# Two slots and not three for the table tiles of the dense products, and a fourth slot for the gather ring

## The edit

The constant `ROWS` (2) takes the place of the 3 slots of the table tiles: they pass through the slots at `zt_f` and `zn(0, D)`. The first slot, `misc`, goes to the gather ring as its fourth slot, free for it once the turned dots are done (`turn_ok`). So the ring turns over 4, 6 and 7 slots instead of 3, 5 and 7, in the same three ranges of gathers; its last former slot, `coef_slot(1, 1)`, drops out. Both first tiles wait for `built` (before, the first waited for `turn_ok` alone), a tile's load waits for the products two tiles back instead of three, and the last 2 tiles instead of 3 are multiplied bank by bank.

```diff
--- before.py
+++ after.py
@@ -106,6 +106,7 @@
 NQ = 4
 EARLY = 13
 VR_0 = 6
+ROWS = 2
 DOTS_FIRST = 10
 STEP0 = (0, PH, 2 * PH)
 
@@ -339,16 +340,16 @@
 
         def row_slot(i):
 
-            return (misc[:, :], zt_f[:, 0:D], zn(0, D))[i % 3]
-
-        R3_SLOTS = (bg(8 * D, D), bg(9 * D, D), zn(D, D), coef_slot(0, 0), coef_slot(1, 0), coef_slot(0, 1), coef_slot(1, 1))
+            return (zt_f[:, 0:D], zn(0, D))[i % ROWS]
+
+        R3_SLOTS = (bg(8 * D, D), bg(9 * D, D), zn(D, D), misc[:, :], coef_slot(0, 0), coef_slot(1, 0), coef_slot(0, 1))
         R3 = 2 * TOPK * PH
-        r3_turns = [i % 3 if i < 64 else (i - 64) % 5 if i < 124 else (i - 124) % 7 for i in range(R3)]
+        r3_turns = [i % 4 if i < 64 else (i - 64) % 6 if i < 124 else (i - 124) % 7 for i in range(R3)]
         acc_3, h_3 = ac(A1 + D, D), ac(A1 + 2 * D, D)
         x1_end, gate_end, gain_end = (coef_slot(0, 2), coef_slot(0, 3), coef_slot(0, 4)), coef_slot(1, 2), coef_slot(1, 3)
         y_end = (coef_slot(0, 5), coef_slot(1, 4))
         END_AT = 100
-        ROWS_WHOLE = P - 3
+        ROWS_WHOLE = P - ROWS
         LAST_V = R3 - TOPK
         SUMMED = range(LAST_V + 2, LAST_V + TOPK - 1, 2)
         diags = zt_f[:, 0:len(SUMMED) * P].rearrange("p (k n) -> p k n", n=P)
@@ -417,7 +418,7 @@
         hot_ok, hot_a, built, c_ok = sem("hot_ok"), sem("hot_a"), sem("built"), sem("c_ok")
         hot_part = sem("hot_part")
         turn_mul, turn_ok = sem("turn_mul"), sem("turn_ok")
-        row_in, row_done = [sem(f"row_in{i}") for i in range(3)], sem("row_done")
+        row_in, row_done = [sem(f"row_in{i}") for i in range(ROWS)], sem("row_done")
         r3_free = sem("r3_free")
         late_in = ring_in + v_in[:LR - RING]
         r3_in = ring_in + v_in[LR - RING:]
@@ -816,11 +817,11 @@
             for i in range(4):
                 sp.wait_ge(grp[2]["sc_st"][i], 16 * (GROUP[2] + grp[2]["before"]))
             for i in range(P):
-                if i < 3:
-                    (lambda: sp.wait_ge(turn_ok, STEPS_U), lambda: sp.wait_ge(built, PAIR * HOTS), lambda: sp.wait_ge(built, PAIR * HOTS))[i]()
+                if i < ROWS:
+                    sp.wait_ge(built, PAIR * HOTS)
                 else:
-                    sp.wait_ge(row_done, i - 2)
-                sp.dma_start(row_slot(i), ev[i * NK:(i + 1) * NK, :]).then_inc(row_in[i % 3], 16)
+                    sp.wait_ge(row_done, i - ROWS + 1)
+                sp.dma_start(row_slot(i), ev[i * NK:(i + 1) * NK, :]).then_inc(row_in[i % ROWS], 16)
                 if i == END_AT:
                     for lb in range(LAST):
                         sp.dma_start(x1_end[lb], x1d[1 + lb]).then_inc(fa_in, 16)
@@ -965,8 +966,10 @@
                         pool.wait_ge(t_done, T_DOTS + STEPS_U * TURNS)
                     elif turn == 2:
                         pool.wait_ge(turn_mul, STEPS_U * TURNS)
-                    elif turn > 2:
-                        pool.wait_ge(row_done, TOPK * (1 + (turn - 3) // 2))
+                    elif turn == 3:
+                        pool.wait_ge(turn_ok, STEPS_U)
+                    else:
+                        pool.wait_ge(row_done, TOPK * (1 + (turn - 4) // 2))
                     pool.indirect_dma_start(R3_SLOTS[turn], None, eu if k < TOPK else ev,
                                             bass.IndirectOffsetOnAxis(ap=sel[:, t % 2, k % TOPK:k % TOPK + 1], axis=0)).then_inc(r3_in[turn], 16)
             pool.wait_ge(kv_out, 16 * 4)
@@ -1434,7 +1437,7 @@
                                         start=(i == 0), stop=(i == P - 1))
 
             for i in range(P):
-                pe.wait_ge(row_in[i % 3], 16 * (i // 3 + 1))
+                pe.wait_ge(row_in[i % ROWS], 16 * (i // ROWS + 1))
                 if i < ROWS_WHOLE:
                     for b in range(PAIR):
                         for c in range(NQ):
```

## The computation

```python
def block(args):                      # one block of 128 tokens
    xb, ib, wb = args
    u = jnp.take(expert_u, ib, axis=0)
    a = jax.nn.gelu(jnp.einsum('nd,nhkd->nhk', xb, u, preferred_element_type=jnp.float32), approximate=False)
    coef = (a * wb).astype(xb.dtype)
    return jnp.einsum('nhk,nhkd->nd', coef, jnp.take(expert_v, ib, axis=0))
```

## Baseline

| what | value |
|---|---|
| time, median of three runs | 4646.01 us |
| the profiled execution, its own time and its span | 4648.74 us, 4646.9 us |
| TensorE matmul, VectorE, GpSimd busy, share of the span | 82%, 62%, 33% |
| DMA, mean of the span | 374 GB/s |
| first product with the table (line 1433), start | 3672.41 us |
| share of the gathers' queue and of SyncE's queue in the DMA engines' span | 57.5%, 37.1% |

### Profiler output for the unedited kernel

How to read it: one execution, slowest core, us unless ns; L and a number is a source line. 1 busy time by engine, 2 the same in 40 slices (tenths; PEclk the granted TensorE clock), 3 DMA queues, 4 the chain that set the end, 5 groups by cost and what they waited for, 6 DMA issues and landing times.

```text
span 4646.9 us, 34164 instructions
## 1 busy us (share of the span) xinstructions
PE 3831.5 (82%) x11856; PEld 1841.0 (40%) x11856; DVE 2874.0 (62%) x3871; ACT 716.0 (15%) x1674; POOL 1525.3 (33%) x1102
## 2 busy tenths in 40 slices
PE   4978989999788899899999896233455799999896
PEld 0333334444344444444444343223344544444342
DVE  2312017988433401267777887999999866666567
ACT  0111001100132210110111011111386400000000
POOL 0000003443333200134542456656665322222223
PEclk7989999999899999999999998666676899999998
DMA  9998998998999878899999999999999799999998
GB/s 375 377 349 302 358 356 335 358 360 355 375 408 409 358 262 319 328 369 385 363 361 393 388 390 389 409 382 409 402 401 397 275 409 396 421 421 422 421 422 341
DMA packets 385255, 1736.82 MB, mean 374 GB/s; under 512 B 26432, under 2 KB 30048, under 8 KB 231248
## 3 DMA queue, kind: packets, MB, share of 16 engines
q0 software_dynamic: 150336, 1079.53, 57.5%
q1 hardware_dynamic: 234768, 655.39, 37.1%
HBM read 1703.00 MB, written 33.13 MB: 374 GB/s over the span
## 4 chain that ended last, share of the span: by engine, by line
PE 35%; DMA 30%; DVE 23%; issue 9%; ACT 1%; POOL 1%; SPq 0%; DVEq 0%; another core or an unknown queue 0%; POOLq 0%; PEldq 0%; ACTq 0%
PE ps L983 27%; DVE big L2376 8%; DMA zone<-in_peer_u,sel 5%; DMA big<-in_peer_u,sel 4%; DMA zone<-in_peer_v,sel 4%; DMA big<-in_w_in 3%; DMA big<-in_peer_v,sel 3%; DMA big<-in_peer_v,zone 2%; DMA big<-in_w_ada 2%; PE ps L1083 2%; DVE activations L2417 1%; PE ps L1142 1%; DMA activations<-in_peer_u,sel 1%; DVE work L1936 1%; DMA activations<-in_peer_v,sel 1%
## 5 line engine op out<-in xcount | busy, mean ns | idle before, releaser
L983 PE MATMUL ps<-big,activations 128*128 128x512 f32 x4032 | 1767.5, 598 | 61.0 <-DMA big<-in_w_in 13.0
L983 PEld LDWEIGHTS ps<-big,activations 128*128 128x128 f32 x4032 | 764.6, 191 | 1046.4 <-issue 981.3
L950 POOL DMA_INDIRECT big<-in_peer_u,sel x224 | 360.8, 1611 | 247.3 <-DVE zt L2376 106.5
L2082 DVE CUSTOM_DVE_ANT_0 big<-big 128x2048 f32<-128x2048 f32 x128 | 289.2, 2290 | 40.3 <-DMA big<-in_peer_u,sel 38.6
L2021 DVE SCALAR_TENSOR_TENSOR big<-big,work 128x2048 f32<-128x2048 f32 x115 | 270.5, 2352 | 65.2 <-DMA big<-in_peer_v,sel 62.3
L918 POOL DMA_INDIRECT big<-in_peer_u,sel x128 | 215.8, 1686 | 284.8 <-DVE zone L2082 247.6
L2011 DVE CUSTOM_DVE_ANT_0 big<-big 128x2048 f32<-128x2048 f32 x114 | 259.8, 2289 | 72.5 <-DMA big<-in_peer_u,sel 71.3
L2376 DVE CUSTOM_DVE_ANT_0 big<-big,zone 128x2048 f32<-128x2048 f32 x112 | 251.6, 2283 | 3.1 <-DMA big<-in_peer_u,sel 2.7
L2376 DVE CUSTOM_DVE_ANT_0 big<-big,activations 128x2048 f32<-128x2048 f32 x112 | 251.6, 2283 | 0.3
L2417 DVE SCALAR_TENSOR_TENSOR activations<-big,work,activations 128x2048 f32<-128x2048 f32 x75 | 176.3, 2351 | 111.8 <-DMA big<-in_peer_v,sel 111.4
L879 POOL DMA_INDIRECT big<-in_peer_v,sel x96 | 169.1, 1761 | 195.7 <-DVE big L2021 147.0
(11 more groups left out here) (289 smaller groups left out, 4807.9 us busy)
## 6 DMA issues: line engine op xcount, KB each, us to landing
big<-in_w_in SPq DMA_DIRECT2D x84, 2048.0 KB, 10.7
big<-in_w_ada SPq DMA_DIRECT2D x48, 2048.0 KB, 12.7
big<-in_w_out SPq DMA_DIRECT2D x24, 2048.0 KB, 11.6
big<-in_peer_w_query SPq DMA_DIRECT2D x24, 2048.0 KB, 10.0
misc<-in_peer_v SPq DMA_DIRECT2D x43, 1024.0 KB
zt<-in_peer_v SPq DMA_DIRECT2D x43, 1024.0 KB
zone<-in_peer_v SPq DMA_DIRECT2D x42, 1024.0 KB
big<-in_w_branch_a SPq DMA_DIRECT2D x12, 2048.0 KB, 19.2
```

The costliest lines, as they stand in the source:

```text
L950: pool.indirect_dma_start(u_slot(m), None, eu, bass.IndirectOffsetOnAxis(ap=sel[:, t % 2, k:k + 1], axis=0)).then_inc(u_in[m % UR], 16)
L983: ins = nc.tensor.matmul(bank(bk), acts[:, k, b * P:(b + 1) * P], w[:, n % WS, k], start=(start and k == 0), stop=(stop and k == KT // 2 - 1))
L2082: V.tensor_tensor_reduce(out=slot(m), in0=slot(m), in1=hcur, scale=1.0, scalar=0.0, op0=ALU.mult, op1=ALU.add, accum_out=dots_0[:, m:m + 1 ...
```

## A guess before measuring

The dense products, slowed by table loads landing late on two slots, were taken to bound the end: 4646 + 84 (products ending at 4668 instead of 4584) - 8 (shorter closing) = 4722 us, range 4665 to 4765.

## On the chip

Run time went up by 3.3%.

The kernel after the change takes 4791.55 us, median of five runs (4786.56 to 4800.43), beside 4642.32 us, again of five runs, for the kernel before on the same chip: a ratio of 1.0326, 95% interval 1.0312 to 1.034. The profiled execution took 4791.55 us, its span 4789.7 us. The forecast was slower, 4722 us, with a range up to 4765 us; the time lies above it.

What follows compares the result with a forecast made beforehand.

Steps and rivals of the forecast that it cites:

- a load beside the gathers needs 9.3 us, and two slots leave it 6.87: Table loads under full gathers: about 9.3 us needed; three slots give 13.7 us, two only 6.87.
- The time of a tile: Dense products while the ring gathers: up to 8.05 us a tile on two slots, taken as 7.7.
- The ring's end: Last block's gather ring: a gather each 3.7 us, last sum reached near 4520 us, about 106 tiles done by then.
- The remaining tiles: After the ring stops: the other 22 tiles load alone at 6.87 us each, ending at 4668 us instead of 4584.
- The five loads at tile 100: Loads at tile 100 that stall TensorE: 18.7 us before the change, some 7 us more with one slot less.
- The closing part: After the last dense products: the closing 62 us shrink by about 8, as seven rows already lie in their slots.
- The fourth ring slot gives nothing: Ring from 3800 to 3900 us: 388 GB/s can rise towards 421, but the ring waits for the table anyway.

## Review

### Why the prediction got the direction right and the size wrong

The main cause of the slowdown, forecast and found: with two slots a table tile's load starts only one tile's products (6.87 us) before it is needed, and beside the ring's gathers it takes 9 to 10 us to land. TensorE therefore waits 131 us for the table instead of 28, restarts at a lower clock after some of the waits, and the dense products, on which the end of the kernel hangs, take 151 us longer. Three runs show it: two slots alone, with the ring left as it was, took 4793.8 us, as much as the whole change (4791.6); a third slot given back from tile 34 on brought 4690.7 us, with 6.87 us a tile soon after; and in the changed kernel itself, once the gathers had stopped, the last load was there 4.8 us after its issue and TensorE was busy for 100 of 100 us (4600 to 4700 us) on the same two slots. What failed in the forecast is the size: a tile's time under the gathers was put at 7.7 us and measured 8.54, and the slower clock behind the waits was not in the sum.

- **That a load beside the gathers needs 9.3 us, and two slots leave it 6.87.** Right. The 9.3 us, read off a single load at the end of the kernel before, is what loads in mid-stage of the changed kernel show as well (9.3, 10.3 and 8.9 us, issued at 4043.7, 4060.2 and 4391.1).
- **The time of a tile, 7.7 us.** This term was mis-sized, and with it the sum. While the ring ran, the first 96 tiles of the changed kernel took 8.54 us each (3663.4 to 4483.4 us). The forecast's round of one load and one tile's products, 16.1 us for two tiles or 8.05 each, had been cut to 7.7 on the supposition that part of the 9.3 us was the load ahead. There the load of 4043.7 had none ahead, as TensorE was already at work on the one before it, and still took 9.3 us; the full value was nearer.
- **What the sum left out: TensorE's clock.** After some of the waits the matmuls run slower: in the changed kernel's timeline up to 4490 us, behind 18 of 55 waits. The eight matmuls behind a wait of 3.50 us took 6.31 us at a granted clock of 0.55, that is, mostly at the 1.2 GHz level; the next ones, after TensorE had been at work again, ran at 1.00 (2.4 GHz). The stage's matmuls were busy 41.9 us longer for it, 28% of its growth, or an estimated 0.33 us for each of the 128 tiles. The trace of the kernel before had this already: behind its wait of 9.29 us two matmuls took 2.04 us, where two of the last ones took 1.02, and the clock from 4561.7 to 4567.0 us was 0.50. The Trainium skill says in "TensorE: Matmul & The Clock Gate", section "Part 1: The HAM clock gate", that the throttled state is the default and activity releases it; on the release these rows agree, 0.55 behind the wait and 1.00 after it.
- **The ring's end.** VectorE was to be through the last block's ring, up to the sums that wait for the products, at 4520 us with 106 tiles done; it was at 4470.9 with some 94 done. The slower tiles left the gathers more of the 421 GB/s: 29.5 MB from 4100 to 4200 us, where the kernel before moved 27.0. The remaining tiles then passed at 6.87 us, as forecast, but for a few waits. Since more of them were left, and each of the others had cost more, the products ended at 4732 us and not at 4668.
- **The five loads at tile 100.** They were to stall TensorE for some 26 us, 18.7 as before and 7 more. The ring had stopped before they were issued (4517.8 us), and the wait was 6.1 us. This error of some 20 us went the other way and by luck brought the forecast nearer to the measured time.
- **The closing part.** The 62 us behind the products were to shrink by 8 us and shrank by 4.
- **The fourth ring slot gives nothing.** Right: it lifted the transfer rate between 3800 and 3900 us from 360 to 421 GB/s in the two kernels with two table slots, and the times are the same, 4793.8 and 4791.6 us, with overlapping intervals (1.0312 to 1.0347 and 1.0312 to 1.034). VectorE only waits longer at its end, 248.5 us in one piece.

Not tried: the fourth ring slot beside three table slots from the outset. With three slots from tile 34 on, the table soon ran at full pace beside the longer ring; what that ring alone would be worth stays open.

### What to carry to other kernels

Count a ring's slots by the time from a load's issue to its first use under the traffic of that stage, not by the time of a load alone: here 4.8 us without the gathers became 9 to 10 us beside them, and the slots must cover it by the time of the tiles in between. A stream that is full on its engine and sets the end should keep its slots; a slot taken from it for a stream that has to wait for it anyway is lost. When a stream runs dry now and then, add to the waits what TensorE's restarts cost.

### What the runs showed of the hardware that was not expected

The two busy DMA queues took turns by packets, not by bytes. With each tile of the changed kernel loaded in two halves, 4 KB rows against the gathers' 8 KB rows, 3813 and 3815 packets passed in 100 us, and the loads got 139 GB/s, a third of all 417 (13.88 of 41.68 MB). In the Trainium skill, "DMA: Bandwidth & Descriptors", section "Queues, rings and completion order", each engine goes round the queues that have work, packet by packet; these counts agree. With 8 KB rows and the third slot back the loads got 15.45 MB in the same 100 us, all that TensorE could use at 6.87 us a tile; halving the rows of a load beside a full queue so cost it part of its share.

A load's 9.3 us beside the gathers were not all transfer. Of the load issued at 4043.72 us in the changed kernel no packet passed in the first 3 us, while 179 of the gathers did. In the next 5 us 127 of its 144 packets passed, in turns with 146 of the gathers, and the last 17 after that. So about a third of the time was spent before the first byte moved; with the gathers stopped, the first packets of a load passed within 1 us of its issue (4703.86). What holds the first packets back beside the gathers is not shown.

TensorE's drop in clock did not follow the length of the wait alone. In the changed kernel's timeline a wait of 2.08 us was followed by slow matmuls, eight in 5.40 us at a granted clock of 0.67, while one of 2.50 us was not, and its eight took 3.70:

```profile
4053.06 3.70 PE L1436 MATMUL ps<-zone,activations 128*128 128x512 f32 x8 [2.50 <-DMA zone<-in_peer_v]
...
4400.04 5.40 PE L1436 MATMUL ps<-zone,activations 128*128 128x512 f32 x8 [2.08 <-DMA zone<-in_peer_v]
```

The granted clock behind the wait of 3.50 us and after it (stretch, length, busy times, PE clock, DMA share, GB/s):

```profile
4070.55:4076.86 6.31, 6.31 (x8) 2.71 (x9) 4.39 (x4) 0.00 (x0) 3.75 (x3) 0.55 1.01 419
4076.86:4087.30 10.44, 10.44 (x25) 4.37 (x23) 9.68 (x22) 0.00 (x0) 2.52 (x3) 1.00 1.01 422
```
